# Decoder trunk on one core: order of the low parts in a norm, and of the copy of a branch's input

## The diff under test

A norm's low parts are made one chunk at a time, from the third chunk on between the chunks, and TensorE waits for each chunk by itself and takes both halves of a chunk one after the other. A low part is put ahead of `prepare(l, 7)`, and the reciprocal of `OSD` is done in two halves with low parts between them. ScalarE copies the input of branches c and b into `yS` ahead of the branch's first gate unit.

```diff
@@ TensorE, project
-                        for m in range(2):
-                            for kk in range(4):
-                                if chunk and j == 0 and m == 0:
-                                    chunk(4 * q + kk)
-                                last = tile(...)
+                        order = [(m, kk) for m in range(2) for kk in range(4)]
+                        if chunk and j == 0:
+                            order = [(m, kk) for kk in range(4) for m in range(2)]
+                        for m, kk in order:
+                            if chunk and j == 0 and m == 0:
+                                chunk(4 * q + kk)
+                            last = tile(...)
@@ TensorE, chunk (start_units and dense_ffn alike)
-                    if k % 2 == 0:
-                        pe.wait_ge(s_h, 8 * l + k // 2 + 1)
+                    pe.wait_ge(s_h, 2 * KD * l + k + 1)
@@ ScalarE, norm
-                    if k % 2:
-                        ins.then_inc(s_hh, 1)
+                    ins.then_inc(s_hh, 1)
@@ ScalarE, mixer
                 for n, b in enumerate(BRANCHES):
+                    src = {"a": AH, "c": UB, "b": YB}[b]
+                    if n:
+                        act.wait_ge(s_used, SIGNAL[l, "y" + BRANCHES[n - 1], 3][1])
+                        act.wait_ge(s_y, 3 * l + {"a": 1, "c": 2, "b": 3}[b])
+                        copy(yS[:, 0, :, :].rearrange("p a b -> p (a b)"), src).then_inc(s_yh, 1)
                     for j in range(4):
                         bank = unit((l, "gate" + b, j))
...
                         act.activation(sig[:, j, :], bank[:, :], ACT.Sigmoid).then_inc(s_uA, 1)
-                        if j == 0:
-                            act.wait_ge(s_y, 3 * l + {"a": 1, "c": 2, "b": 3}[b])
-                            src = {"a": AH, "c": UB, "b": YB}[b]
+                        if n == 0 and j == 0:
+                            act.wait_ge(s_y, 3 * l + 1)
                             copy(yS[:, 0, :, :].rearrange("p a b -> p (a b)"), src).then_inc(s_yh, 1)
@@ VectorE, norm
-                    if k in (3, 5, 7) and (l, second) != (1, 1):
-                        norm_low(l, second, k - 3)
+                    if k > 1 and (l, second) != (1, 1):
+                        norm_low(l, second, k - 2)
                 if (l, second) != (1, 1):
                     norm_low(l, second, KD - 2)
+                    norm_low(l, second, KD - 1)
@@ VectorE, norm_low
-            def norm_low(l, second, first):
-                dve.wait_ge(s_hh, 4 * (2 * l + second) + first // 2 + 1)
-                dve.wait_ge(s_xr, KD * (2 * l + second) + first + 2)
-                for k in (first, first + 1):
-                    ...
+            def norm_low(l, second, k):
+                dve.wait_ge(s_hh, KD * (2 * l + second) + k + 1)
+                dve.wait_ge(s_xr, KD * (2 * l + second) + k + 1)
+                sh = 24 * second + k
+                STT(hS[:, 1, k, :], merged[:, k, :], mod[:, l, sh:sh + 1], hS[:, 0, k, :].bitcast(F32),
+                    ALU.add, ALU.subtract).then_inc(s_h, 1)
@@ VectorE, mixer
                 keep_scores(l, 5)
+                low_parts(SIGNAL[l, "ah", 1][2] + AHEAD)
                 prepare(l, 7)
...
-                link(dve.reciprocal(OSD, OSD))
+                link(dve.reciprocal(half(OSD, 0), half(OSD, 0)))
+                low_parts(SIGNAL[l, "g", 0][2] + AHEAD)
+                link(dve.reciprocal(half(OSD, 1), half(OSD, 1)))
```

More of the change, by code:

```diff
@@ L670, in project @@
                         w = next_split()
-                        for m in range(2):
-                            for kk in range(4):
-                                if chunk and j == 0 and m == 0:
-                                    chunk(4 * q + kk)
-                                last = tile(bank[:, m * T:(m + 1) * T], w, 4 * q + kk, kk * 256 + m * P,
-                                            q == 0 and m == 0 and kk == 0, q == 1 and kk == 3)
+                        order = [(m, kk) for m in range(2) for kk in range(4)]
[4 more added lines that the diff above has]
+                                chunk(4 * q + kk)
+                            last = tile(bank[:, m * T:(m + 1) * T], w, 4 * q + kk, kk * 256 + m * P,
+                                        q == 0 and m == 0 and kk == 0, q == 1 and kk == 3)
                         last.then_inc(s_used, 1)
@@ L784, in start_units @@
                         for kk in range(4):
-                            if n == 0 and m == 0 and kk % 2 == 0:
-                                pe.wait_ge(s_h, kk // 2 + 1)
+                            if n == 0 and m == 0:
+                                pe.wait_ge(s_h, kk + 1)
                             last = tile(banks[n][:, m * T:(m + 1) * T], w, 4 + kk, kk * 256 + m * P, False, kk == 3)
@@ L848, in mixer @@
                     start_units()
-                    pe.wait_ge(s_h, 4)
+                    pe.wait_ge(s_h, KD)
                 def chunk(k):
@@ L920, in dense_ffn @@
                                 stream(banks[0], FILL_NORM)
[L921 to L927, removed]
+                            order = [(m, kk) for m in range(2) for kk in range(4)]
+                            if pair == 0 and which == 0:
+                                order = [(m, kk) for kk in range(4) for m in range(2)]
+                            for m, kk in order:
+                                k = 4 * q + kk
+                                if pair == 0 and which == 0 and m == 0:
+                                    pe.wait_ge(s_h, KD + k + 1)
+                                last = tile(banks[m][:, which * T:(which + 1) * T], w, k, kk * 256 + m * P,
+                                            k == 0, k == KD - 1)
                             last.then_inc(s_used, 1)
@@ L1005, in _ @@
                 if k % 2 == 0:
-                    pe.wait_ge(s_hh, 3 * KD // 2 + k // 2 + 1)
+                    pe.wait_ge(s_hh, 3 * KD + k + 2)
                 for tt in range(TT):
@@ L1206, in start_norm @@
                         if k % 2:
-                            ins.then_inc(s_hh if h else s_hf, 1)
+                            ins.then_inc(s_hh if h else s_hf, 2 if h else 1)
                     for k in (0, 2) if h == 0 else ():
@@ L1210, in start_norm @@
                         copy(hS[:, 0, k:k + 2, :].rearrange("p a b -> p (a b)"),
-                             merged[:, k:k + 2, :].rearrange("p a b -> p (a b)")).then_inc(s_hh, 1)
+                             merged[:, k:k + 2, :].rearrange("p a b -> p (a b)")).then_inc(s_hh, 2)
                 high_parts(4)
@@ L1585, in start_norm @@
                 low_parts(1)
-                norm_low(0, 0, 4)
-                norm_low(0, 0, 6)
+                for k in range(4, KD):
+                    norm_low(0, 0, k)
                 low_parts(3)
                 for k in (0, 2):
-                    dve.wait_ge(s_hh, k // 2 + 1)
+                    dve.wait_ge(s_hh, k + 2)
                     TTN(hS[:, 1, k:k + 2, :].rearrange("p a b -> p (a b)"), merged[:, k:k + 2, :].rearrange("p a b -> p (a b)"),
-                        hS[:, 0, k:k + 2, :].rearrange("p a b -> p (a b)").bitcast(F32), ALU.subtract).then_inc(s_h, 1)
-            def norm_low(l, second, first):
-                dve.wait_ge(s_hh, 4 * (2 * l + second) + first // 2 + 1)
-                dve.wait_ge(s_xr, KD * (2 * l + second) + first + 2)
-                for k in (first, first + 1):
[L1599 to L1605, removed]
+                        hS[:, 0, k:k + 2, :].rearrange("p a b -> p (a b)").bitcast(F32), ALU.subtract).then_inc(s_h, 2)
+            def norm_low(l, second, k):
[4 more added lines that the diff above has]
+                    ALU.add, ALU.subtract).then_inc(s_h, 1)
             def half(buf, j):
```

## The computation

```python
h = rmsnorm(x, norm_mix_w[l]) * (1.0 + sc1) + sh1
proj = h @ w_in                       # a_b .. c_v, gate_a, gate_b, gate_c
y_a = short_conv_mixer(a_b, a_c, a_h, conv_w) @ w_br_a
y_b = hgrn2_mixer(b_q, b_f, b_i, b_g, lb, hgrn_norm_w) @ w_br_b
y_c = chunked_sgu(c_u, c_v, sgu_norm_w, sgu_w, sgu_b) @ w_br_c
merged = jax.nn.sigmoid(gate_a) * y_a + jax.nn.sigmoid(gate_b) * y_b + jax.nn.sigmoid(gate_c) * y_c
x = x + g1 * (merged @ w_o)
h = rmsnorm(x, norm_ffn_w[l]) * (1.0 + sc2) + sh2
x = x + g2 * (swiglu(h, w1, w3, w2) if l % 2 == 0 else moe_swiglu(h, ...))
...
return rmsnorm(x, final_norm_w)
```

## Where the time went without the edit

| | before |
|---|---|
| median of 3 runs | 1558.95 us (1558.29 to 1560.47) |
| profiled execution | 1562.43 us, span 1560.7 us |
| TensorE (PE) busy | 1537.4 us, 99% |
| VectorE (DVE) busy | 1293.1 us, 83% |
| ScalarE (ACT) busy | 954.8 us, 61% |
| mean granted TensorE clock | 0.989 |
| chain that ended last | PE 89%, DVE 7%, issue 2%, DMA 1%, ACT 1% |

### One profiled run, no edit

One profiled execution on the slowest core, in us unless ns is written; L12 is line 12 of the kernel. 1 busy time (PEld: TensorE's weight loads), 2 busy tenths in 40 slices (PEclk: granted clock), 3 DMA queues, 4 the chain that ended last, 5 costly groups with the idle time before them and its releaser, 6 DMA issues.

```text
span 1560.7 us, 26529 instructions
## 1 busy us (share of the span) xinstructions
PE 1537.4 (99%) x9681; PEld 1327.0 (85%) x9681; DVE 1293.1 (83%) x1507; ACT 954.8 (61%) x1103; POOL 39.3 (3%) x46
## 2 busy tenths in 40 slices
PE   8999999999999999999999999999999999999998
PEld 8999999999999998999977777777777777777775
DVE  7896878777765796878679989899898998989898
ACT  3525544444444534534468777787877778787785
POOL 0000000000000000000020000000000000000200
PEclk8999999999999999999899999999999999999999
DMA  9943879388983643989469999999999999999994
GB/s 347 303 149 119 272 270 310 109 271 286 321 310 122 203 135 110 349 298 373 135 216 385 391 384 393 388 371 379 380 370 387 360 382 382 367 383 362 392 390 164
DMA packets 260769, 469.01 MB, mean 301 GB/s; under 512 B 15748, under 2 KB 129596, under 8 KB 260692
## 3 DMA queue, kind: packets, MB, share of 16 engines
q1 hardware_dynamic: 257168, 456.75, 82.6%
q0 software_dynamic: 3248, 11.11, 2.0%
q10 hardware_dynamic: 276, 0.09, 0.0%
HBM read 453.90 MB, written 14.00 MB: 300 GB/s over the span
## 4 chain that ended last, share of the span: by engine, by line
PE 89%; DVE 7%; issue 2%; DMA 1%; ACT 1%; SPq 0%; ACTq 0%; DVEq 0%
PE psU L647 63%; PE psA L647 24%; DVE split L1396 2%; DMA raw<-in_w_in_dram 1%; PE psA L1089 1%; DVE adacc L1474 1%; DVE sc L1649 0%; DVE work L1716 0%; PE psU L1048 0%; DMA merged<-in_sgu_norm_w_dram 0%; DVE work L1633 0%; DVE work L1626 0%; DVE work L1625 0%; DVE work L1764 0%; DVE merged L1514 0%
## 5 line engine op out<-in xcount | busy, mean ns | idle before, releaser
L1174 ACT ACTIVATE split<-raw 128x1024 fp32r<-128x1024 f32 x750 | 783.3, 1059 | 358.9 <-PE psU L647 173.2
L1893 DVE TENSOR_TENSOR split<-raw,split 128x1024 fp32r<-128x1024 f32 x528 | 615.6, 1221 | 21.8 <-ACT split L1174 20.2
L647 PE MATMUL psU<-split,xE 128*104 128x512 f32 (+1 forms) x2304 | 497.1, 375 | 0.5 <-DVE xE L2020 0.5
L647 PE MATMUL psU<-hS,split 128*128 128x256 f32 x3840 | 472.8, 285 | 8.9 <-DVE hS L1600 4.7
L647 PEld LDWEIGHTS psU<-hS,split 128*128 128x128 f32 x3840 | 466.2, 193 | 12.1 <-issue 6.1
L647 PEld LDWEIGHTS psU<-split,xE 128*104 128x104 f32 x2304 | 366.4, 168 | 118.2 <-issue 0.9
L1396 DVE TENSOR_TENSOR split<-raw,split 128x1024 fp32r<-128x1024 f32 x222 | 264.2, 1220 | 67.0 <-ACT split L1174 66.6
L647 PE MATMUL psA<-split,hidE 128*104 128x512 f32 x1056 | 249.3, 395 | 0.0
L647 PEld LDWEIGHTS psA<-split,hidE 128*104 128x104 f32 x1056 | 175.5, 168 | 63.9
L1474 DVE SCALAR_TENSOR_TENSOR adacc<-raw,cact,adacc 128x1024 f32<-128x1024 f32 x56 | 71.8, 1282 | 3.6
L647 PE MATMUL psU<-yS,split 128*128 128x256 f32 x576 | 70.1, 283 | 0.0
(11 more groups left out here) (255 smaller groups left out, 882.1 us busy)
## 6 DMA issues: line engine op xcount, KB each, us to landing
raw<-in_moe_w_dram SPq DMA_DIRECT2D x528, 512.0 KB, 7.2
raw<-in_w_in_dram SPq DMA_DIRECT2D x116, 512.0 KB, 5.7
raw<-in_ada_w_dram SPq DMA_DIRECT2D x96, 512.0 KB, 7.2
raw<-in_ffn_w_dram SPq DMA_DIRECT2D x66, 512.0 KB, 6.9
raw<-in_w_o_dram SPq DMA_DIRECT2D x16, 512.0 KB, 8.8
token_rows<-sc SPq DMA_DIRECT2D x10, 512.0 KB, 9.6
raw<-in_w_br_a_dram SPq DMA_DIRECT2D x8, 512.0 KB, 8.8
raw<-in_w_br_c_dram SPq DMA_DIRECT2D x8, 512.0 KB, 8.7
```

The source lines that it names most:

```text
L647: return pe.matmul(o, a, b, start=start, stop=stop, skip_group_check=True)
L1174: return act.activation(o, i, ACT.Copy)
L1893: TTN(split[:, slot, 1, :], raw[:, (RAW0 + n) % RAW, :], split[:, slot, 0, :].bitcast(F32), ALU.subtract).then_inc(s_lo, 1)
```

## Expected

TensorE was taken to bound the kernel (99% busy), fed by six split slots that ScalarE and VectorE refill. 1559 + 13 (gaps) + 3 (clock) - 8 (savings) = 1567 us, range 1561.5 to 1573.0.

## Measured

New time over old: 1.0134, so slower.

The kernel after takes 1580.8 us (median of 4 runs, 1579.47 to 1583.94) against 1558.65 us before: a ratio of 1.0134, 95% interval 1.0116 to 1.0151. It is slower, as forecast, but by 22 us and not by 8, and lies outside the range.

A forecast was written before the change was run, and what follows sets the result against it.

The forecast's parts named there:

- The gaps at the handovers: TensorE waits for copy, high part, low part and bank after y: 4.2 us, 2.4 after branch a; 13.2 in two layers.
- The cost ends with the first piece: At each handover, only the chain to the first gate piece was counted, 4.2 us with handovers; no later piece was priced.
- The clock: Gaps of this length may lower TensorE's clock again, as after the gap at 714.5 us; 3 us added.
- The savings: Waits removed at the norms, at low parts between long VectorE operations and in layer 1: about 8 us in all.
- the norm of layer 0, The norm of layer 1: One of the two norms that feed a full stretch of products; about 1 us saved from each.
- the low part before the long preparation: Among the low parts now placed between the long VectorE operations, together expected to save some 4 us.
- The halved reciprocal: Among the long VectorE operations that low parts now stand between, together expected to save some 4 us.
- The old wait of 1.8 us: Layer 1's wait after a late copy of yS, with a clock of 0.70 for some 4 us after; expected to go.

The follow-up runs named there:

- The VectorE part alone: The change with ScalarE's copy of yS put back behind the first gate unit, VectorE and TensorE edits kept, against the kernel before: 1556.03 us against 1559.85, ratio 0.9974.

## Looking back

### Why the prediction was right in its direction and wrong in its size

The main cause: ScalarE's copy of yS was put ahead of the high parts of the next branch's gate pieces, and it can't start until the previous branch's last y product. So while TensorE runs the 11.5 us of y products, neither ScalarE nor VectorE prepares weights, and TensorE, which used to find the next gate pieces ready, must wait for them at four handovers. With the copy put back alone the kernel took 1556.0 us; with the copy moved alone, 1583.7 us; with one line that writes the high parts before the copy, 1555.6 us, all against 1559.9 us before.

- **The gaps at the handovers: right.** The prediction summed copy, high part, low part and eviction to 4.2 us, less 1.84 us behind branch a, 13.2 us in all. The traces show shifts of 2.4 and 4.1 us in each layer, 13.0 us in all. The Trainium skill, "Trainium Architecture — The Big Picture", section "What this means for kernel authors", says that engines are independent until a semaphore ties them; the trace agrees: a wait of ScalarE for TensorE's `s_used`, 10.9 us long, ties the copy to the y products, and all that stands behind it in ScalarE's program waits too.
- **The cost ends with the first piece: wrong. This is the step that failed.** The prediction counted until the first gate piece was ready, put later pieces at nothing, and added only 3 us for the clock; the gate stretches behind the four gaps grew by 8.0 us. VectorE had stood idle for 12 to 16 us, and the four low parts and the multiplies that empty the y banks, which it did before beside the y products, now came after them; the four ada products and the low part of yS stood behind these, and only then the fifth low part. The fifth gate piece of branch b was ready only 19.3 us after the end of y, where four pieces at full clock take 11.5 us. That is 7.8 us for this handover, where the prediction had 4.2. With the clock kept up by filler products in the gaps (into a bank that nobody reads), TensorE still started the fifth piece only 19.3 us after y, and the kernel was no faster (1582.6 us). With the fifth and sixth low parts made earlier and no filler it was no faster either (1583.5 us). With both it fell to 1575.4 us. Then the seventh piece was late by 2.4 us, behind the same backlog on VectorE.
- **The clock: right in kind, too small.** The prediction added 3 us for a lowered clock after the gaps. All four, the two of 2.27 us as well as the two of 3.95 us, were followed by windows at a granted clock of 0.50 to 0.70. The products that follow took 24.59 and 25.83 us instead of 23.28 in branch c, and the first four pieces 13.27 and 14.16 us instead of some 11.7 in branch b: 7.9 us in all. By the Trainium skill, "TensorE: Matmul & The Clock Gate", section "HAM oscillation — how this bites in real kernels", waits for data between matmuls make the clock fall and the next matmuls start at half rate; the trace agrees, with 20 products started in 4 us at a clock of 0.50 where 36 start at 1.00, that is 1.2 and 2.4 GHz. This cost and the late fifth piece overlap, so they can't be added: filler alone gained nothing, and the same filler gained 8.0 us once the low parts came early.
- **The savings: too large.** Foreseen were 8 us. The VectorE part alone saved 3.8 us, ratio 0.9974 (0.9961 to 0.9988). In its profile the norm of layer 0 gave 1.3 us and the low part before the long preparation 1.1 us in each layer. The norm of layer 1 gave 0.2 us, as a new wait of 0.9 us followed it. The halved reciprocal gave nothing, as its wait of 1.2 us moved to the next gate unit. The old wait of 1.8 us at the fifth gate piece of layer 1's branch b, which the prediction took to vanish, was still 1.4 us there with the VectorE part alone and 1.1 us with the whole change. It went only in the kernel that wrote the high parts before the copy.
- **Later losses: not foreseen.** Waits for low parts of 2.3 us stood ahead of layer 1's last projection, and layer 0's norm ran at a clock of 0.50, 1.65 us longer by start times. The waits appear in four of the five profiles in which the high parts stand behind the copy (not in the one with filler alone), and in none of the three in which they don't; what makes them was not tried. That the loss in the norm comes from the change is not shown: the same stretch ran below full clock in the kernel with the high parts first, which has no gaps, and at full clock in the one with filler and early low parts.
- **The sum, from the start times of the same work in the two traces:** 13.0 us at the handovers, 8.0 us in the gate stretches (lower clock and late fifth piece, less the old wait in layer 1), 2.5 us at layer 1's last projection and 1.65 us in the norm and behind it are 25.2 us. Less 3.7 us won in the other stages this gives the 21.5 us by which the span grew. Against the 8 us that were forecast, the gaps came out as foreseen; 5.0 us more were lost in the gate stretches and 4.2 us behind them, and 4.3 us less were won elsewhere (the old wait was among the forecast savings and is counted in the gate stretches here).

### What to carry to other kernels

Before an engine is given a wait at a new place, list what stands behind it in its program that another engine will need during that wait; the one line that does this work first was worth 25 us here. When a producer stands still, price the whole backlog and not only its first item: ask at each later item when it was ready before, and what serial work is now ahead of it. And price a lowered clock together with the next wait for data: where the data is late, a faster engine only waits longer.

### What the runs showed of the hardware that was not expected

The granted clock also fell where TensorE was never idle. With the high parts written before the copy, the window from 292 to 294 us, full of products of one column and filler, had a clock of 0.55, and the kernel with the copy put back had 1.00 there, with the same work before it from 283 us on (59 and 58 products started in 7 us, both at 1.00). Twelve filler products took 4.46 us in the one and 2.84 us in the other. The kernel before does it too: from 776 to 780 us, with TensorE busy all 4 us, its clock was 0.50. In the norm of layer 0 five of the eight profiles of this case have the low clock and three (the kernel before, the one with the copy put back, and the one with filler and early low parts) have not. One profile of each can't say whether this belongs to the kernel or to the run; at 1.6 us it is over a third of what the VectorE part saves (3.8 us), so that single profiles don't settle a difference of 2 us here.
